# Folding the norm gain into the weights in SBUF, with split LayerNorm squares and more output banks

## The chip, the cores and the metric

The kernel runs on the 8 cores of one Trainium2 chip. Each core computes 4096 tokens of the sequence by itself, with 128 tokens before them as a halo; nothing is exchanged. The metric is the device time of the slowest core in microseconds.

## What is computed

Four residual layers over x of shape (2, 16384, 1024), and a final RMSNorm. Even layers are a convolution module ("conv"), odd layers a causal pooling mixer ("pool"); each has a gate path z.

```python
for i in range(4):
    hn = rmsnorm(h, norm_g[i])          # x * rsqrt(mean(x^2) + eps) * g
    j = i // 2
    if i % 2 == 0:                      # conv: a, b, z = split(hn @ w_in[j], 3)
        u = a * sigmoid(b)
        u = causal_depthwise_conv31(u) + dw_b
        u = layernorm(u)                # mean and variance over the 1024 channels
        y = (silu(u) * silu(z)) @ w_out[j]
    else:                               # pool: u, z = split(hn @ w_in[j], 2)
        d = causal_mean(u, w=2|4|8|16 by channel group) - u
        y = ((grouped(d, w_grp[j]) + b_grp) * scale * silu(z)) @ w_out[j]
    h = h + y
return rmsnorm(h, final_g)
```

## The kernel before

**Layout and order.** Channels lie on the 128 partitions in 8 groups (q), tokens along the free axis in blocks of 128. The 33 blocks of a core are cut into five tiles of 7, 7, 7, 6 and 6 blocks; a tile's x stays in SBUF through all four layers. A tile is cut into groups of two blocks (256 tokens). Tile 0 has groups of 1, 2, 2, 2 blocks, tiles 1 and 2 of 2, 2, 2, 1, tiles 3 and 4 of 2, 2, 2. An *item* is one group in one layer, a *step* is all the items of one layer in one tile: 20 steps of four or three items, then the tile's final norm and stores.

**The engines' queues.** The program writes out each engine's instructions in order (classes `_Q`, `_Res`). Dependencies are by name: `hn`, `gt3`, `ps5`, `WA0` to `WA15`, `WB0` to `WB12`. Only TensorE is taken to run in order with itself; on the other engines an instruction that reads or writes what its predecessor wrote also waits for that predecessor's semaphore.

**Weights.** WA holds a conv layer (w_in as 8 x 3072 columns, then w_out), WB a pool layer (w_in as 8 x 2048 columns, w_grp, w_out), both bf16, one buffer each. After the last output projection of step s `after_phase5` queues the load for step s + 2 into the same buffer in pieces of 2048 columns (16 for WA, 13 for WB); `pump`, called between units of the in-projection, issues them on GpSimd's queue, two at a time. All loads of a buffer count on one semaphore. The conv taps (Wd) are built at the start, stored to DRAM and loaded again for each conv group, on GpSimd's queue too.

**An item** goes through five phases:
- `phase1a` (`rms_stage`): ScalarE squares x into hnb, TensorE sums it by a matmul with ones (PSUM bank 6), ScalarE takes the root into st_a.
- `phase1b` (`hn_stage`, L307): VectorE takes the reciprocal of st_a and makes hnb = x * gain * st_a in 8 instructions, one for each q.
- `phase2` (L369): the in-projection. A conv item has 8 units of three groups of 8 matmuls (a, b, z) into banks 0, 1, 4 and 2, 3, 5; ScalarE does Tanh on b and Silu on z, VectorE the product into ub. A pool item has 2 units a block (uT, 512 columns, banks 0, 1, 4, copied out by ScalarE) and then 8 units for z. After each unit `pop` takes a share of a list `fill`: the list is spread so that it is empty two units before the end.
- `phase3` (L438): conv: SyncE copies shifted rows of ub into Rb by DMA, TensorE does 32 tap matmuls for each q into banks 4 and 5 in turn, ScalarE evacuates with the bias into vb (L484); one Square of all of vb into gtb (L489); two sums by matmuls with ones. Pool: matmuls with the pooling matrix PM into banks 4, 5, 7, 6, evacuations into vb (L516), then the group matmuls into banks 0 to 3, evacuated by ScalarE into gtb (L530).
- `phase4_steps` (L535): the list of steps for `fill`: for conv a chain of statistics and ten steps of normalise, Silu, times gate (11 in all), for pool two multiplications. Then `phase5`: the output projection, 8 groups of 8 matmuls into banks 7 and 5 in turn, each added to x by VectorE (L327).

**The pipeline.** The main loop over items i does: phase3(i), phase2(i+1) with fill = phase4(i), phase5(i) with phase1a(i+2) in its middle (ahead of the fifth output group), phase1b(i+2). So TensorE's in-order stream is: conv or pooling of i, in-projection of i+1, half of the output projection of i, the sum for the norm of i+2, the other half. ScalarE's order follows the same program: the evacuations of i+1 mixed with the steps of i, then the Square of i+2.

**The start.** Both weight buffers are queued and issued, then x of tile 0 is loaded, and item 0 goes through phases 1a, 1b and 2.

Of the kernel before, what the change touches and what calls it, by code (L numbers as in the profile page):

```python
# [13 lines left out]
NQ = 8  # L14
# [153 lines left out]
def build_program():  # L168
# [10 lines left out]
    with ExitStack() as es:  # L179
# [54 lines left out]
        def slot(b, h, N):  # L234
            return ps[b][:, h * 256:h * 256 + N]

        def pcol(c):
            return prm[:, c:c + 1]
# [68 lines left out]
        def hn_stage(L, k0, nb, xres):  # L307
            N = 128 * nb
            DVE.op(lambda q: q.reciprocal(out=st_a[:, 0:N], in_=st_a[:, 0:N]), reads=["st_a"], writes=["st_a"])  # L309
            for qq in range(NQ):  # L310
                DVE.op(lambda q, qq=qq: q.scalar_tensor_tensor(  # L311
                    out=hnb[:, qq, 0:N].rearrange("p (b t) -> p b t", b=nb),
                    in0=x_sb[:, k0:k0 + nb, qq, :], scalar=pcol(P_GAIN + L * 8 + qq),
                    in1=st_a[:, 0:N].rearrange("p (b t) -> p b t", b=nb),
                    op0=ALU.mult, op1=ALU.mult),
                    reads=xres + ["st_a", "prm"], writes=["hn"])

        def outproj_stage(Wt, wres, base, k0, nb, xres, mask_halo, mid=None):
            N = 128 * nb
            for dq in range(NQ):  # L320
                if dq == 4 and mid is not None:
                    mid()
                b, h = (7 if dq % 2 == 0 else 5), 0
                PE.mm_group([dict(out=slot(b, h, N), lhsT=Wt[:, base + eq * 1024 + dq * 128: base + eq * 1024 + dq * 128 + 128],
# [113 lines left out]
        def phase3(it, mid):  # L438
# [9 lines left out]
            if it.kind == "conv":  # L448
# [14 lines left out]
                for qq in range(NQ):  # L463
# [14 lines left out]
                    for kk in range(16):  # L478
                        for m in range(2):
# [5 lines left out]
                                                                 bias=pcol(P_DWB + j * 8 + qq), scale=1.0),  # L485
                           reads=[f"ps{4 + par}", "prm"], writes=[f"v{qq}"])
                vres = [f"v{q}" for q in range(NQ)]
                gres = [f"gt{q}" for q in range(NQ)]
                ACT.op(lambda q: q.activation(out=gtb[:, :, 0:N], in_=vb[:, :, 0:N], func=AF.Square),  # L489
                       reads=vres, writes=gres)  # L490
                PE.mm_group([dict(out=slot(6, 0, N), lhsT=ones[:], rhs=vb[:, q, 0:N], start=(q == 0), stop=(q == NQ - 1))
# [157 lines left out]

        queue_weights("A", 0)  # L650
        if nlay > 1:
            queue_weights("B", 0)
        pump(1000)
        load_x(0)
# [6 lines left out]
        for i, it in enumerate(items):  # L661
            nxt = items[i + 1] if i + 1 < len(items) else None
            nxt2 = items[i + 2] if i + 2 < len(items) else None
            phase3(it, lambda: None)
            fill = phase4_steps(it)
            if nxt is not None:
                phase2(nxt, fill)
# [101 lines left out]
```

How the kernel before makes its waits and increments, by code:

```python
    def replay(self, q):  # L154
        for it in self.prog:
            if it[0] == "w":
                q.wait_ge(it[1], it[2])
            elif it[0] == "i":
                ins = it[1](q)
                if it[2] is not None:
                    ins.then_inc(it[2], it[3])
            else:
                ins = q.matmul(**it[1])
                if it[2] is not None:
                    ins.then_inc(it[2], it[3])
```

## Time and profile before

| | |
|---|---|
| median of 2 runs | 3377.8 us (3351.7 and 3404.0) |
| the profiled execution | 3345.5 us |
| span of its slowest core (all cores: 3318.0 to 3344.0) | 3344.0 us |
| mean granted TensorE clock, all cores | 0.918 to 0.927 |
| TensorE busy (matmul) | 2566.1 us, 77% |
| ScalarE busy | 1375.5 us, 41% |
| VectorE busy | 1205.9 us, 36% |
| GpSimd busy | 553.0 us, 17% |
| chain that ended last | PE 56%, DMA 15%, DVE 9%, SP's queue 5%, ACT 5%, issue 5% |

The profile is of one execution, on the slowest core. PE is TensorE, DVE VectorE, ACT ScalarE, POOL GpSimd, SP SyncE. A group of instructions is named by its line, engine, operation and tiles; L163 is the helper through which all matmuls go, so matmuls are told apart by their tiles. "Idle before" is the time that the engine stood still just before an instruction, and the name behind the arrow is what ended that. In a timeline a row is a run of equal instructions: start, how long, what, how many. Average busy shares mix phases with different limits, so the stretches around an edit have to be looked at by themselves. "PEclk" is the granted TensorE clock, 1.00 being 2.4 GHz and 0.50 being 1.2 GHz.

### The profile page before, as it was taken

The page shows a single profiled execution, that of the slowest core. Times are in us where ns is not written, and L with a number is a line of the kernel's source. Part 1 is how long each engine was busy: PE and PEld are TensorE (multiplying, and loading weights), DVE is VectorE, ACT ScalarE, POOL GpSimd, SP SyncE. Part 2 cuts the span into 40 slices and gives each one's busy share as a digit, 9 for nine tenths or more (in the row PEclk, how much of TensorE's full clock was granted, in tenths as well). Part 3 has the DMA queues.
Part 4 walks back from the last instruction along what each step waited for, and adds up shares of the span by engine and source line. Part 5 has one row for each costly group of instructions (what it writes and reads, how often), then busy time and mean ns, then how long its engine had stood idle before and what let it go on. Part 6 is the DMA issues. An engine that isn't in the chain of part 4 may idle for free.

```text
span 3344.0 us, 71642 instructions; the slowest of 8 cores (3318.0 to 3344.0 us)
## 1 busy us (share of the span) xinstructions
PE 2566.1 (77%) x27016; PEld 2104.7 (63%) x27016; DVE 1205.9 (36%) x2714; ACT 1375.5 (41%) x2631; POOL 553.0 (17%) x971
## 2 busy tenths in 40 slices
PE   0169796978598987784879877857897885988786
PEld 0168565855486676663866776647766764867665
DVE  0124332434243333434343243342433333433244
ACT  0134452544244543552445444533543452444344
POOL 9011102110111112101121112111103111111110
PEclk9889898989798999996999999979998997999998
DMA  4953538354833655258346363674268269255721
GB/s 140 187 132 90 102 74 184 84 110 89 190 98 91 111 117 153 73 107 205 100 121 108 88 138 117 111 164 133 70 113 192 78 124 209 73 113 118 151 67 45
DMA packets 195313, 398.62 MB, mean 119 GB/s; under 512 B 46240, under 2 KB 107680, under 8 KB 193056
## 3 DMA queue, kind: packets, MB, share of 16 engines
q0 software_dynamic: 87984, 303.49, 42.7%
q1 hardware_dynamic: 106992, 90.55, 9.4%
q8 instruction: 222, 3.64, 0.4%
q14 instruction: 115, 0.94, 0.1%
HBM read 473.59 MB, written 25.17 MB: 149 GB/s over the span
## 4 chain that ended last, share of the span: by engine, by line
PE 56%; DMA 15%; DVE 9%; SPq 5%; ACT 5%; issue 5%; POOL 2%; another core or an unknown queue 1%; DVEq 0%; ACTq 0%; POOLq 0%
PE ps L163 56%; DMA Rb<-ub 7%; SPq L473 5%; DMA Wd<-wds 5%; DVE hnb L311 3%; DMA out<-x_sb 2%; ACT gtb L489 2%; DVE x_sb L354 1%; POOL Wd L258 1%; DVE st_a L309 1%; DVE st_a L352 1%; ACT vb L484 1%; ACT L432 1%; DVE st_c L561 1%
## 5 line engine op out<-in xcount | busy, mean ns | idle before, releaser
L163 PE MATMUL ps<-hnb,WA 128*128 128x256 bf16 (+1 forms) x6912 | 727.4, 269 | 116.9 <-DMA WA<-wa 50.1
L163 PEld LDWEIGHTS ps<-hnb,WA 128*128 128x128 bf16 x6912 | 642.8, 100 | 198.3 <-issue 122.3
L163 PE MATMUL ps<-Rb,Wd 128*64 128x256 bf16 (+1 forms) x6912 | 424.5, 286 | 304.1 <-DMA Rb<-ub 165.5
L163 PEld LDWEIGHTS ps<-Rb,Wd 128*64 128x64 bf16 x6912 | 389.4, 121 | 338.0 <-issue 336.6
L327 DVE TENSOR_TENSOR x_sb<-x_sb,ps 128x256 f32<-128x256 f32 (+1 forms) x576 | 229.6, 399 | 709.1 <-PE ps L163 704.4
L405 DVE SCALAR_TENSOR_TENSOR ub<-tmp,ps 128x256 bf16<-128x256 f32 (+1 forms) x288 | 114.4, 398 | 932.3 <-ACT tmp L402 713.5
L484 ACT ACTIVATE vb<-ps,prm_sb 128x256 bf16<-128x256 f32 (+1 forms) x288 | 131.8, 458 | 774.5 <-PE ps L163 774.5
L163 PE MATMUL ps<-WB,hnb 128*128 128x512 bf16 x1056 | 264.4, 414 | 40.9 <-DVE hnb L311 37.7
L457 POOL DMA_DIRECT2D Wd<-wds x432 | 229.7, 541 | 361.7 <-PE ps L163 355.0
L311 DVE SCALAR_TENSOR_TENSOR hnb<-x_sb,prm_sb,st_a 128x256 bf16<-128x256 f32 (+1 forms) x576 | 266.1, 462 | 62.9 <-DVE st_a L309 2.2
L163 PE MATMUL ps<-hnb,WB 128*128 128x256 bf16 (+1 forms) x2304 | 253.0, 269 | 30.9 <-ACT szb L432 30.3
L163 PE MATMUL ps<-gtb,WB 128*128 128x256 bf16 (+1 forms) x2304 | 252.4, 267 | 16.3 <-DVE gtb L545 14.5
L163 PEld LDWEIGHTS ps<-hnb,WB 128*128 128x128 bf16 x2304 | 212.0, 100 | 74.1 <-issue 43.7
L163 PE MATMUL ps<-gtb,WA 128*128 128x256 bf16 (+1 forms) x2304 | 251.5, 266 | 7.5 <-DVE gtb L586 5.2
L412 POOL COPY hist<-ub 128x256 bf16<-128x256 bf16 x36 | 14.4, 401 | 1382.5 <-DVE ub L405 1382.5
L163 PEld LDWEIGHTS ps<-gtb,WB 128*128 128x128 bf16 x2304 | 206.8, 99 | 51.3 <-issue 19.3
L163 PEld LDWEIGHTS ps<-gtb,WA 128*128 128x128 bf16 x2304 | 204.7, 98 | 44.6 <-issue 12.0
L163 PEld LDWEIGHTS ps<-WB,hnb 128*128 128x128 bf16 x1056 | 108.8, 105 | 186.8 <-issue 88.3
L581 ACT ACTIVATE gtb<-tmp,prm_sb 128x256 bf16<-128x256 f32 (+1 forms) x288 | 167.9, 583 | 131.2 <-DVE tmp L575 128.0
L163 PE MATMUL ps<-hnb,ones 128*128 128x256 bf16 (+1 forms) x712 | 93.6, 279 | 146.6 <-ACT hnb L297 146.6
L163 PEld LDWEIGHTS ps<-hnb,ones 128*128 128x128 bf16 x712 | 67.7, 103 | 160.7 <-issue 151.7
L297 ACT ACTIVATE hnb<-x_sb 128x2048 bf16<-128x2048 f32 (+1 forms) x89 | 158.1, 1777 | 10.8 <-DVE x_sb L327 10.8
(57 smaller groups left out, 2683.4 us busy)
## 6 DMA issues: line engine op xcount, KB each, us to landing
Wd<-wds POOLq DMA_DIRECT2D x432, 256.0 KB, 4.9
WA<-wa POOLq DMA_DIRECT2D x160, 512.0 KB, 28.9
WB<-wb POOLq DMA_DIRECT2D x130, 512.0 KB, 27.6
uT<-wds POOLq DMA_DIRECT2D x144, 256.0 KB, 5.9
Rb<-ub SPq DMA_DIRECT2D x480, 36.0 KB, 3.5
x_sb<-x SPq DMA_DIRECT2D x33, 512.0 KB, 10.8
Rb<-ub SPq DMA_DIRECT2D x480, 34.0 KB, 3.9
out<-x_sb SPq DMA_DIRECT2D x15, 1024.0 KB, 11.0
```

Source lines behind the costliest of these rows:

```text
L163: ins = q.matmul(**it[1])
L258: POOL.op(lambda q, wp=wp, dwc=dwc: q.tensor_tensor(out=Wd[wp][:], in0=prm[:, P_ID:P_ID + 64].unsqueeze(1).to_broadcast([128, 32, 64]), in ...
L297: ACT.op(lambda q: q.activation(out=hnb[:, :, 0:N].rearrange("p q (b t) -> p b q t", b=nb), in_=xview(k0, nb), func=AF.Square), reads=xres ...
L309: DVE.op(lambda q: q.reciprocal(out=st_a[:, 0:N], in_=st_a[:, 0:N]), reads=["st_a"], writes=["st_a"])
L311: DVE.op(lambda q, qq=qq: q.scalar_tensor_tensor(out=hnb[:, qq, 0:N].rearrange("p (b t) -> p b t", b=nb), in0=x_sb[:, k0:k0 + nb, qq, :], ...
L327: DVE.op(lambda q, dq=dq, b=b, h=h: q.tensor_tensor(out=x_sb[:, k0:k0 + nb, dq, :], in0=x_sb[:, k0:k0 + nb, dq, :], in1=slot(b, h, N).rear ...
L405: DVE.op(lambda q, ti=ti, abk=abk, qq=qq: q.scalar_tensor_tensor(out=ub[:, qq, H:H + N], in0=tmp[ti][:, 0:N], scalar=1.0, in1=slot(abk, 0, N),
L457: POOL.dma_group(d_wdld[wp], [lambda q, wp=wp, widx=widx, hf=hf: q.dma_start(out=Wd[wp][:, 16 * hf:16 * hf + 16, :].rearrange("p a b -> p ...
L473: fns.append(lambda q, i=i, m=m, rs=rs, qq=qq: q.dma_start(out=Rb[rs][64 * i:64 * i + 64, m, 16 * i:H + N], in_=ub[64 * m:64 * m + 64, qq, ...
L484: ACT.op(lambda q, par=par, qq=qq: q.activation(out=vb[:, qq, 0:N], in_=slot(4 + par, 0, N), func=AF.Identity, bias=pcol(P_DWB + j * 8 + q ...
L489: ACT.op(lambda q: q.activation(out=gtb[:, :, 0:N], in_=vb[:, :, 0:N], func=AF.Square), reads=vres, writes=gres)
L581: ACT.op(lambda q: q.activation(out=gtb[:, qq, 0:N], in_=tmp[ti][:, 0:N], func=AF.Silu, bias=pcol(P_LNB + j * 8 + qq), scale=pcol(P_LNG + ...
```

## The change

Four edits. `hn_stage` no longer multiplies by the gain: two tensor_tensor instructions over four q each multiply x by st_a, broadcast over q. The gain is multiplied into the rows of w_in in SBUF instead: `scale_steps` gives 8 ScalarE Copy instructions in place, one for each q of the contraction, over 3072 (WA) or 2048 (WB) columns, with the gain column as scale. Each names all the pieces of its buffer as read and written. At the start WA is loaded and scaled, then WB, before the first item. In the loop, when the item whose phase2 comes next is the last of its step, all pending loads are issued and the 8 copies for the following step are appended to `fill`. The first two steps' weights are scaled at the start, the other 18 in the loop, in nine WA and nine WB sets. In the conv phase3 the one Square is replaced by 8 Squares from PSUM, each right behind its evacuation. The output projection uses banks 7, 5, 0, 1, 2, 3, 7, 5.

```diff
         def hn_stage(L, k0, nb, xres):
-            for qq in range(NQ):
-                DVE.op(lambda q, qq=qq: q.scalar_tensor_tensor(
-                    out=hnb[:, qq, 0:N].rearrange("p (b t) -> p b t", b=nb),
-                    in0=x_sb[:, k0:k0 + nb, qq, :], scalar=pcol(P_GAIN + L * 8 + qq),
-                    in1=st_a[:, 0:N].rearrange("p (b t) -> p b t", b=nb),
-                    op0=ALU.mult, op1=ALU.mult),
-                    reads=xres + ["st_a", "prm"], writes=["hn"])
+            for hq in range(2):
+                DVE.op(lambda q, hq=hq: q.tensor_tensor(
+                    out=hnb[:, 4 * hq:4 * hq + 4, 0:N].rearrange("p q (b t) -> p b q t", b=nb),
+                    in0=x_sb[:, k0:k0 + nb, 4 * hq:4 * hq + 4, :],
+                    in1=st_a[:, 0:N].rearrange("p (b t) -> p b t", b=nb).unsqueeze(2).to_broadcast([128, nb, 4, 128]),
+                    op=ALU.mult),
+                    reads=xres + ["st_a"], writes=["hn"])
+
+        def scale_steps(kind, L):
+            Wt, wres, C = (WA, WA_RES, 3072) if kind == "A" else (WB, WB_RES, 2048)
+
+            def mk(kq):
+                def step():
+                    ACT.op(lambda q: q.activation(out=Wt[:, kq * C:(kq + 1) * C], in_=Wt[:, kq * C:(kq + 1) * C],
+                                                  func=AF.Copy, scale=pcol(P_GAIN + L * 8 + kq)),
+                           reads=wres + ["prm"], writes=wres)
+                return step
+            return [mk(kq) for kq in range(NQ)]
...
-                b, h = (7 if dq % 2 == 0 else 5), 0
+                b, h = (7, 5, 0, 1, 2, 3, 7, 5)[dq], 0
...
+                    ACT.op(lambda q, par=par, qq=qq: q.activation(out=gtb[:, qq, 0:N], in_=slot(4 + par, 0, N), func=AF.Square,
+                                                                 bias=pcol(P_DWB + j * 8 + qq), scale=1.0),
+                           reads=[f"ps{4 + par}", "prm"], writes=[f"gt{qq}"])
...
-                ACT.op(lambda q: q.activation(out=gtb[:, :, 0:N], in_=vb[:, :, 0:N], func=AF.Square),
-                       reads=vres, writes=gres)
...
         queue_weights("A", 0)
+        pump(1000)
+        for st_ in scale_steps("A", 0):
+            st_()
         if nlay > 1:
             queue_weights("B", 0)
-        pump(1000)
+            pump(1000)
+            for st_ in scale_steps("B", 1):
+                st_()
         load_x(0)
...
             fill = phase4_steps(it)
+            if nxt is not None and nxt.kind != "final" and nxt.last_of_step:
+                si_ = step_list.index((nxt.t, nxt.L))
+                if si_ + 1 < len(step_list) and si_ + 1 >= 2:
+                    t2_, L2_ = step_list[si_ + 1]
+                    pump(1000)
+                    fill = fill + scale_steps("A" if L2_ % 2 == 0 else "B", L2_)
             if nxt is not None:
                 phase2(nxt, fill)
```

## Rows read from the trace of the kernel before

**Rows 1.** The page: the span, and the DMA issues (KB each, median us to landing).

```profile
span 3344.0 us, 71642 instructions; the slowest of 8 cores (3318.0 to 3344.0 us)
...
Wd<-wds POOLq DMA_DIRECT2D x432, 256.0 KB, 4.9
```

**Rows 2.** Tiles WB, then WA: what ended TensorE's idle time (us, times).

```profile
  DVE hnb L311: 37.7, 20
...
  DVE hnb L311: 46.8, 8
```

**Rows 3.** Table of waits: who waited for whom, us, times, longest.

```profile
PE ps L163 <- ACT gtb L489: 31.9, 36, 1.0
```

**Rows 4.** Timeline of a two-block conv item: start, us, engine, line, what, count.

```profile
1630.19 1.91 ACT L297 ACTIVATE hnb<-x_sb 128x2048 bf16<-128x2048 f32 x1
...
1640.12 4.62 DVE L311 SCALAR_TENSOR_TENSOR hnb<-x_sb,prm_sb,st_a 128x256 bf16<-128x256 f32 x8
```

**Rows 5.** Instruction groups, shapes apart: count, then busy us, mean ns, idle before.

```profile
L311 DVE SCALAR_TENSOR_TENSOR hnb<-x_sb,prm_sb,st_a 128x256 bf16<-128x256 f32 x480 | 232.4, 484 | 52.0 <-DVE st_a L309 2.0
...
L484 ACT ACTIVATE vb<-ps,prm_sb 128x256 bf16<-128x256 f32 x240 | 114.1, 475 | 648.8 <-PE ps L163 648.8
...
L516 ACT ACTIVATE vb<-ps 128x256 bf16<-128x256 f32 x240 | 73.1, 403 | 66.0 <-PE ps L163 65.7
...
L489 ACT ACTIVATE gtb<-vb 128x2048 bf16<-128x2048 bf16 x30 | 57.3, 1911 | 2.7
...
L489 ACT ACTIVATE gtb<-vb 128x1024 bf16<-128x1024 bf16 x6 | 6.3, 1057 | 0.6
...
L332 DVE TENSOR_TENSOR x_sb<-x_sb,prm_sb 128x1024 f32<-128x1024 f32 x4 | 4.9, 1225 | 0.4
```

**Rows 6.** Windows: length, busy us of PE, PEld, DVE, ACT, POOL, PEclk, DMA.

```profile
1782.40:1784.50 2.10, 2.04 (x5) 0.73 (x6) 1.21 (x2) 0.00 (x0) 2.10 (x5) 0.50 1.02 215
1789.96:1798.67 8.71, 8.55 (x75) 7.08 (x74) 0.00 (x0) 4.63 (x11) 0.00 (x0) 1.00 1.04 160
1846.60:1851.00 4.40, 3.31 (x56) 3.12 (x54) 0.00 (x0) 3.19 (x10) 0.00 (x0) 1.00 0.00 0
1628.35:1630.19 1.84, 1.84 (x19) 1.66 (x17) 1.26 (x4) 1.65 (x7) 0.00 (x0) 1.00 0.07 9
```

**Rows 7.** Timeline of a two-block pool item, TensorE and ScalarE.

```profile
1782.46 8.48 PE L163 MATMUL ps<-WB,hnb 128*128 128x512 bf16 x32 [1.64 <-DVE hnb L311]
...
1789.36 0.60 ACT L422 ACTIVATE uT<-ps 128x512 bf16<-128x512 f32 x1 [1.19 <-PE ps L163]
...
1798.67 1.90 ACT L297 ACTIVATE hnb<-x_sb 128x2048 bf16<-128x2048 f32 x1
...
1801.60 1.04 PE L163 MATMUL ps<-hnb,ones 128*128 128x256 bf16 x8
```

**Rows 8.** WA load of tile 3's first pool step; then its last item's in-projection.

```profile
L286 POOL DMA_DIRECT2D WA<-wa x16: 533/603/666, 2419.4 to 2427.2; - x16
...
DMA to landing us min/median/max: 6.9/27.6/46.3
...
2455.58 7.07 PE L163 MATMUL ps<-WB,hnb 128*128 128x512 bf16 x32 [1.62 <-DVE hnb L311]
```

**Rows 9.** The start: WB load, item 0's norm, in-projection and first convolution.

```profile
L289 POOL DMA_DIRECT2D WB<-wb x13: 666/716/766, 74.5 to 80.8; - x13
...
DMA to landing us min/median/max: 61.8/78.4/94.3
...
81.37 1.06 ACT L297 ACTIVATE hnb<-x_sb 128x1024 bf16<-128x1024 f32 x1
...
85.44 3.54 DVE L311 SCALAR_TENSOR_TENSOR hnb<-x_sb,prm_sb,st_a 128x128 bf16<-128x128 f32 x8 [0.17 <-DVE st_a L309]
...
133.77 12.27 PE L163 MATMUL ps<-hnb,WA 128*128 128x128 bf16 x192 [50.07 <-DMA WA<-wa]
...
176.86 4.87 PE L163 MATMUL ps<-Rb,Wd 128*64 128x128 bf16 x96 [27.47 <-DMA Wd<-wds]
```

## Prediction

> **What bounds the kernel now.** I read the page first, then the groups of instructions with shapes kept apart, then the table of waits, and last the timelines of the last item of a step, because that is where the change puts its new work. The profiled execution took 3345.5 us for a span of 3344.0 [rows 1]; all sums below start from 3345.5. The two plain runs shown are 3351.7 and 3404.0, so the profiled execution is like the faster of them and 1% under their median. The chain that ended last is mostly TensorE, and in the middle of a step TensorE runs without a gap. So a microsecond counts only if it makes TensorE wait, or ends a wait of it. Two such waits lie near the edits: for the normalised activations hnb, 37.7 us in 20 waits before the pool in-projection and 46.8 us in 8 before the convolution's [rows 2], and for the big Square ahead of the LayerNorm sums, 31.9 us in 36 waits [rows 3]. ScalarE is the engine to watch: it works in program order, and its evacuations of PSUM, its Square for the next item's norm and now the weight copies share one queue.
>
> **Part 1, hn_stage.** Eight scalar_tensor_tensor of 256 elements become two tensor_tensor of 1024 with st_a broadcast. The eight take 4.62 us from first to last [rows 4], while eight times 0.484 is 3.87 [rows 5]; the difference over seven gaps says that an instruction that waits for its own predecessor adds 0.1 us. The nearest row for the new form is the f32 tensor_tensor of 1024 elements at 1.225 us [rows 5]. Two of them and one gap are 2.55 us, so an item saves 2.07 us. It is worth only what TensorE waited: of the twenty waits before the pool in-projection four are near 2.9 and the rest about 1.64, as the one of [rows 7]. Cut by 2.07 each at most, they give 4 x 2.07 + 16 x 1.6 = 34 and 8 x 2.07 = 17, 51 us. After a wait of 1.64 us the granted clock was 0.50, that is 1.2 GHz [rows 6], and the 32 matmuls of 512 columns took 8.48 us [rows 7] against 7.07 after an equal wait elsewhere, where they ran at the warm rate [rows 8]. Where the wait vanishes, that 1.4 us comes back; I count ten places, 14 us. Gain 65 us. The lower bound is 40 (no clock regained, something else late by then), the upper 90.
>
> **Part 2, LayerNorm square.** The single Square of 2048 elements, 1.911 us, goes; each convolution tile gets its own Square from PSUM beside its evacuation (0.475 us, [rows 5]). ScalarE then works about 0.95 us for each convolution group of 32 matmuls, and TensorE has another bank for the group between, so the bank is free in time. The last Square ends half a microsecond after the last evacuation, while the first LayerNorm sum still runs. The 31.9 us [rows 3] go: gain 32 us, between 20 and 35.
>
> **Part 3, output projection banks.** TensorE hardly waits between output groups now, and most of what waits there is for the pooling matmuls that follow, whose banks 5 and 7 stay last in the new order too. I count nothing. The cover is that banks 0 to 3 are free early; the copies of part 4 take that cover away, and it is in their price.
>
> **Part 4, the weight scaling.** The gain must be multiplied into the input projection after every load. That is eight ScalarE copies for a set, each over 2048 columns (pool, WB) or 3072 (convolution, WA), for 20 sets: two at the start, and 18 (nine of each) put into the fill list of the last item of a step. The nearest row is a bf16 ScalarE instruction of 2048 elements at 1.911 us, and 1024 take 1.057, so the slope is 0.834 ns an element and 3072 make 2.765 [rows 5]. The copy has its scale in a per-partition column; an evacuation with such a column took 0.475 against 0.403 without [rows 5], which is 0.07. Every copy also reads and writes all of WA or WB by name, so it waits for its predecessor, 0.1 more. A WB copy is 2.08 and a set 16.7 us; a WA copy is 2.94 and a set 23.5 us. No row shows the copy itself; the bounds are the bare 1.911 (a set 15.3) and twice the gap (17.5).
>
> What is queued behind them is the point: the Tanh and Silu evacuations of the item in hand, then the Square for the item after it. TensorE has three banks of each kind ahead, then stops, and in the middle of the output projection it waits for that Square.
>
> Convolution set, in the last pool item. Copies start after the third uT evacuation, at 1789.96 in the item of [rows 7]. From there to the Square at 1798.67 ScalarE was busy 4.63 of 8.71 us [rows 6], so it had 4.1 idle; and the Square ended 1.0 before TensorE wanted it (1798.67 + 1.90 against 1801.60, [rows 7]). The set holds TensorE up by 23.5 - 4.1 - 1.0 = 18.4 us. In a one-block item ScalarE has only 1.2 idle (3.19 of 4.40, [rows 6]): 21.3 us. In the short steps of tiles 3 and 4 (three items) the copies also come before their data. The last WA piece is issued at 2427.2 and lands 46.3 later, 2473.5; the last item starts at 2455.58 and its third evacuation leaves about 7.5 us later (as in [rows 7]), at 2463.1 [rows 8]. ScalarE stands 10.4 us more with everything queued behind it: 28.8. There are two sets of the first kind (tile 0), four of the second (tiles 1, 2), three of the third: 36.8 + 85.2 + 86.4 = 208 us.
>
> Pool set, in the last convolution item. The 19 fill steps are now dealt over six units, so ScalarE's work for the previous item's normalisation moves ahead of the Tanh and Silu of two units, 1.1 us; from the end of the last such Silu to the Square at 1630.19 [rows 4] it was busy 1.65 of 1.84 [rows 6], idle 0.2, and I take the same 1.0 of slack. 16.7 + 1.1 - 0.2 - 1.0 = 16.6, taken for all nine: 149 us. WB has 13 pieces against WA's 16, its load is issued an item or more ahead as well, and convolution items last longer, so I take it as landed.
>
> After each of the 18 stalls TensorE comes back at 1.2 GHz, as after the wait in [rows 6, 7]: 1.4 us each, 25 us.
>
> The short steps also swallow what part 1 gives their first two items, because the landing of WA does not move: 3 x 2 x 2.5 = 15 us of the 65.
>
> **Part 5, the start.** TensorE now starts the first item when WA is in, at 133.77 [rows 9]. In the changed order ScalarE scales WA (to 157.2), waits for WB, whose last piece is issued at 80.8 and takes 94.3, that is 175.1, and scales it until 191.8. Only then comes the first item's Square. From that Square (81.37) to the last hnb (88.98) it was 7.6 us, less 2 by part 1: TensorE starts at 197.4, 64 later. But part of this was lost anyway: the first convolution waited until 176.86 for taps queued behind WB [rows 9]. Those loads follow the projection (12.3) and a copy on GpSimd, so they are now issued at about 211 with a free queue and land in 4.9 [rows 1], so the convolution begins at 216: net 39 us. Bounds 30 and 64.
>
> **Sum.** 208 + 149 + 25 + 39 - (65 - 15) - 32 = +339 us; 3345.5 + 339 = 3684 us, 10% slower.
>
> **Rivals.** Copies at two elements a cycle. The slope of 0.834 would halve, a WB copy would be 1.23 and a WA copy 1.66, the sets 9.8 and 13.3 us; 9 x 6.9 + 9 x 10.2 = 154 us less, 3530 us. Against it: the bf16 rows, 1.911 and 1.057 for 2048 and 1024 elements [rows 5], which are in a form that could have had it. The Trainium skill, page "VectorE: DVE Perf Modes", section on the TRN2 errata, gives ScalarE from SBUF to SBUF as 224 plus elements over an acceleration factor of 2 or 4, in cycles of 1.2 GHz. By that rule 2048 elements at factor 2 would take 1.04 us, as an estimate from the page; this trace disagrees with its 1.911.
>
> Copies hidden (the one that ends on the other side). If TensorE were never held, only the start would be paid: 3345.5 + 39 - 65 - 32 = 3288 us, not slower. It decides where ScalarE's idle time behind the first copy is at least the set's length: 4.1 against 23.5, and 0.2 against 16.7 [rows 6]. The whole stretch would have to be three times as long.
>
> Stalls that cost more than themselves. If each of the 18 stalls keeps the clock at 1.2 GHz through the rest of the output projection and delays the tap loads of the next convolution, 4 us each instead of 1.4 seem possible: 47 us more, 3731 us. For it: taps are issued only once the last ub is written, and the cover is a few microseconds.
>
> **How the numbers follow.** The forecast 0.70, dearer stalls 0.15, half-price copies 0.11, hidden copies 0.04. The range goes from 3570 (gains at their upper bounds, the sets at 15.3 and 22.1, no clock loss) to 3750 (the start at 64, longer gaps, dearer stalls) and leaves the last two cases out. About 2% is what a measurement of this kernel can tell from no change. Faster by over 2% needs more than the hidden case: 0.02; within 2%: 0.03; slower: 0.95.
>
> **What would show it.** ScalarE's busy time should rise by some 10 x 23 + 10 x 16 = 390 us, with copies of about 2.0 and 2.8 us. TensorE should have 18 new idle stretches of 10 to 25 us ending on ScalarE, in the last item of a step, and the first in-projection should begin near 197. The waits for the big Square should be gone and those for hnb small. I am wrong if the copies are short, if TensorE runs on through them, or if a wait that stood there anyway (taps, weights) shrinks by as much.

## The result, and the profile after

The changed kernel took 3622.34 us at the median of 11 runs, against 3349.23 us at the median of 10 for the kernel before. The ratio is 1.0832, with a 95% interval from 1.0815 to 1.0849: slower by 8.3%. On the 3345.5 us of the profiled execution before, that is +278 us, or 3624. The forecast was +339, or 3684; its range, 3570 to 3750, holds the result. In some runs one die of the chip ran disturbed; each ratio below is over undisturbed runs, measured beside the kernel before on the same chip, and it is the ratio that counts where a median seems to say otherwise.

The page of the kernel after, its span and its engines' busy time, then the shares of the chain that ended last by line:

```profile
span 3616.5 us, 71047 instructions; the slowest of 8 cores (3604.4 to 3616.5 us)
...
PE 2600.1 (72%) x26980; PEld 2146.1 (59%) x27016; DVE 1106.7 (31%) x2282; ACT 1781.3 (49%) x3043; POOL 553.2 (15%) x971
...
PE ps L163 45%; DMA Rb<-ub 6%; SPq L484 4%; DMA Wd<-wds 4%; DMA WA<-wa 4%; ACT WA L323 3%; ACT WB L323 3%; DMA out<-x_sb 2%; DVE x_sb L365 1%; DVE tmp L584 1%; DMA prevT<-uT 1%; ACT gtb L542 1%; DVE st_c L573 1%; ACT hnb L297 1%
```

ScalarE's busy time went up from 1375.5 us on the page of before to 1781.3, and the copies are now links of that chain. The groups of instructions, shapes apart, of the new lines (count, then busy us, mean ns, idle before and what ended it):

```profile
L323 ACT ACTIVATE WA<-WA,prm_sb 128x3072 bf16<-128x3072 bf16 x80 | 228.5, 2856 | 41.6 <-DMA WA<-wa 40.6
L323 ACT ACTIVATE WB<-WB,prm_sb 128x2048 bf16<-128x2048 bf16 x80 | 160.0, 2000 | 20.0 <-DMA WB<-wb 14.9 <-ACT WB L323 0.4
L311 DVE TENSOR_TENSOR hnb<-x_sb,st_a 128x1024 bf16<-128x1024 f32 x120 | 147.0, 1225 | 13.1 <-DVE st_a L309 1.6
L498 ACT ACTIVATE gtb<-ps,prm_sb 128x256 bf16<-128x256 f32 x240 | 112.1, 467 | 0.0
...
L163 PE MATMUL ps<-Rb,Wd 128*64 128x256 bf16 x5760 | 369.2, 289 | 238.7 <-DMA Rb<-ub 115.7 <-DMA Wd<-wds 102.9 <-ACT gtb L498 11.1
...
L163 PE MATMUL ps<-gtb,ones 128*128 128x256 bf16 x240 | 31.1, 273 | 0.0
```

The copies are busy for 388.5 us (390 forecast). The two-instruction hnb takes 1225 ns each where the eight took 484 each [rows 5], and the Squares from PSUM 467. The table of waits after (who waited for whom, us, times, longest):

```profile
PE ps L163 <- ACT hnb L297: 272.0, 35, 191.6
...
PE ps L163 <- ACT szb L443: 172.4, 76, 19.1
...
PE ps L163 <- DVE gtb L598: 57.7, 30, 7.4
...
PE ps L163 <- DVE hnb L311: 32.7, 6, 8.1
...
PE ps L163 <- ACT gtb L498: 12.0, 11, 1.3
```

Two waits of before shrank. The wait for hnb was 84.8 us in 29 over the whole run before, of which 37.7 and 46.8 are in [rows 2]; 32.7 us are left. The 31.9 us in 36 for the big Square [rows 3] are gone: the LayerNorm sum that waited for it (ps<-gtb,ones) now has no idle time before it. The 12.0 us in 11 for the small Squares of L498 are another wait: there the tap matmuls (ps<-Rb,Wd) stand until a Square has read their bank. Against that, TensorE waits 172.4 us in 76 for the Silu evacuations szb of L443, where it waited 30.3 in 39 before. The longest wait, 191.6 us, is the start (before: 82.7, and then 50.1 for WA). Next, the start itself (start us, us, engine, line, what, count, idle before):

```profile
135.41 23.48 ACT L323 ACTIVATE WA<-WA,prm_sb 128x3072 bf16<-128x3072 bf16 x8
173.78 16.65 ACT L323 ACTIVATE WB<-WB,prm_sb 128x2048 bf16<-128x2048 bf16 x8 [14.88 <-DMA WB<-wb]
190.34 1.04 ACT L297 ACTIVATE hnb<-x_sb 128x1024 bf16<-128x1024 f32 x1
...
196.02 13.22 PE L163 MATMUL ps<-hnb,WA 128*128 128x128 bf16 x192 [3.38 <-DVE hnb L311]
...
216.29 3.78 PE L163 MATMUL ps<-Rb,Wd 128*64 128x128 bf16 x64 [3.69 <-DMA Wd<-wds]
```

WA is scaled, ScalarE waits for WB with nothing else it may do, scales it, and only then takes the Square of the first item. TensorE starts at 196.02 (before: 133.77 [rows 9]; forecast: 197.4) and reaches the first convolution at 216.29 (before: 176.86; forecast: 216). No copy in the loop waits for WB; the 14.88 us here are the only such wait.

### The profile page after: what moved, and what is told of

Read it like the earlier page. It is cut to its first block, busy times and chain, and to the rows that moved or that the text cites. A ratio compares the mean times of both kernels' runs of the same rounds, so it can differ in the third digit from the quotient of the medians.

```text
span 3616.5 us, 71047 instructions; the slowest of 8 cores (3604.4 to 3616.5 us)
## 1 busy us (share of the span) xinstructions
PE 2600.1 (72%) x26980; PEld 2146.1 (59%) x27016; DVE 1106.7 (31%) x2282; ACT 1781.3 (49%) x3043; POOL 553.2 (15%) x971
## 4 chain that ended last, share of the span: by engine, by line
PE 45%; DMA 17%; ACT 12%; issue 9%; DVE 6%; SPq 5%; another core or an unknown queue 4%; POOL 1%; DVEq 0%; ACTq 0%; POOLq 0%
PE ps L163 45%; DMA Rb<-ub 6%; SPq L484 4%; DMA Wd<-wds 4%; DMA WA<-wa 4%; ACT WA L323 3%; ACT WB L323 3%; DMA out<-x_sb 2%; DVE x_sb L365 1%; DVE tmp L584 1%; DMA prevT<-uT 1%; ACT gtb L542 1%; DVE st_c L573 1%; ACT hnb L297 1%
## 5 line engine op out<-in xcount | busy, mean ns | idle before, releaser
L163 PE MATMUL ps<-hnb,WA 128*128 128x256 bf16 (+1 forms) x6912 | 742.1, 272 | 105.9 <-DVE gtb L598 56.3
L163 PEld LDWEIGHTS ps<-hnb,WA 128*128 128x128 bf16 x6912 | 653.1, 102 | 191.4 <-issue 117.0
L163 PE MATMUL ps<-hnb,WB 128*128 128x256 bf16 (+1 forms) x2304 | 284.2, 284 | 172.3 <-ACT szb L443 171.5
L163 PE MATMUL ps<-gtb,WA 128*128 128x256 bf16 (+1 forms) x2304 | 269.3, 278 | 69.7 <-ACT szb L420 40.1
L163 PEld LDWEIGHTS ps<-gtb,WA 128*128 128x128 bf16 x2304 | 218.6, 102 | 109.7 <-issue 77.5
L163 PE MATMUL ps<-gtb,WB 128*128 128x256 bf16 (+1 forms) x2304 | 265.6, 278 | 16.1 <-DVE gtb L557 15.1
L163 PEld LDWEIGHTS ps<-gtb,WB 128*128 128x128 bf16 x2304 | 222.0, 103 | 50.1 <-issue 18.9
L323 ACT ACTIVATE WA<-WA,prm_sb 128x3072 bf16<-128x3072 bf16 x80 | 228.5, 2856 | 41.6 <-DMA WA<-wa 40.6
L163 PE MATMUL ps<-WB,hnb 128*128 128x512 bf16 x1020 | 228.6, 382 | 14.0 <-ACT gtb L542 9.8
L309 DVE RECIPROCAL st_a<-st_a 128x256 f32<-128x256 f32 (+1 forms) x72 | 116.1, 1613 | 218.5 <-ACT st_a L303 218.5
```

Of the source, the lines that this page charges most:

```text
L163: ins = q.matmul(**it[1])
L323: ACT.op(lambda q: q.activation(out=Wt[:, kq * C:(kq + 1) * C], in_=Wt[:, kq * C:(kq + 1) * C], func=AF.Copy, scale=pcol(P_GAIN + L * 8 + ...
```

## The experiments

Each run's time is compared with the kernel before on the same chip. To say where time goes, the end of an item is taken as the last addition of its output projection to x_sb on VectorE of core 4, and the duration of each of the 72 items is compared between two kernels. "In an item" below is such a difference, of one core in one execution. The copies run during the in-projection of a step's last item. In TensorE's order the output projection of the item ahead comes behind that, so it is the item ahead whose end comes later; "an item with a WA set" or "with a WB set" is that one.

**e1_no_copies: the kernel after without part 4.** The multiplication by the norm gain is left out altogether; all else, and so parts 1 to 3, is as in the kernel after.

```diff
-            return [mk(kq) for kq in range(NQ)]
+            return []
```

> The changed kernel with the weight copies left out (the gain of the norm is then not applied anywhere, so the output lacks it); the short hnb, the split Squares and the bank order stay. The change came out 62 us below the forecast sum. Theory A (the gains were sized right at 65 + 32 = 97 us and the stalls too high): about 3349 - 97 = 3252 us. Theory B (the stalls were right and the gains too small, by the 62 us and nothing else): about 3349 - 159 = 3190 us. In either, no stall ends on a copy, and the start is as before the change.

Measured: 3237.51 us, ratio 0.9657 [0.9638, 0.9676], that is -115 us. Its table of waits:

```profile
PE ps L163 <- DVE hnb L311: 28.9, 4, 8.2
```

So the wait for hnb fell by 56 us (51 forecast), and the cores' mean granted clock rose from about 0.92 to 0.93. The gain is 115 us, with an interval from 108 to 121: neither the 97 of theory A nor the 159 of B. The whole of the loss, and more, is the copies: without them the change is 3.4% faster than before.

**e4_only_copies: the kernel before with part 4 alone.** The same 160 copies at the same places, each with a column of ones as its scale, so that the weights stay as they are.

```diff
...
+                    ACT.op(lambda q: q.activation(out=Wt[:, kq * C:(kq + 1) * C], in_=Wt[:, kq * C:(kq + 1) * C],
+                                                  func=AF.Copy, scale=one1[:, 0:1]),
+                           reads=wres + ["eps"], writes=wres)
...
```

> The kernel before with the 160 ScalarE copies of the change at the same places, scale column all ones, and nothing else changed: the price alone. Theory B (stalls sized right): 208 + 149 + 25 + 39 = 421 us more than before, 3770 us. Theory A (stalls too high by 62 us): about 3708 us. If the copies cost little by themselves and the loss came from their meeting with the split Squares or the banks, under 3600 us.

Measured: 3730.31 us, ratio 1.1145 [1.1096, 1.1193], +383 us (interval 367 to 399), where the forecast's terms for the copies with their clock term and the start make 421. In items:

```
                                  forecast      measured
WB sets, last conv item (9)       18.0 each     17.6 18.7 17.2 19.3 17.0 18.7 18.8 16.7 19.7   sum 164
WA sets, tile 0 (2)               19.8 each     15.5 15.9
WA sets, tiles 1 and 2 (4)        22.7 each     19.5 19.6 19.5 19.5
WA sets, tiles 3 and 4 (3)        30.2 each     24.9 26.1 25.5                        WA sum 186
start, end of the first item      39            43
```

164 + 186 + 43 = 393. The other 53 items of core 4 became 8 us shorter in sum (each between -3.2 and +4.1), which gives the 385 us by which its span grew. The WA sets are what was over-sized: 221 forecast, 186 measured.

**e2_only_hn, e3_only_squares, e5_only_banks: the kernel before with part 1, part 2 or part 3 alone,** each taking over that part of the diff shown ahead. e2 leaves the norm gain out.

```diff
# e2
-            for qq in range(NQ):
+            for hq in range(2):
+                DVE.op(lambda q, hq=hq: q.tensor_tensor(
...
# e3
+                    ACT.op(lambda q, par=par, qq=qq: q.activation(out=gtb[:, qq, 0:N], in_=slot(4 + par, 0, N), func=AF.Square,
...
-                ACT.op(lambda q: q.activation(out=gtb[:, :, 0:N], in_=vb[:, :, 0:N], func=AF.Square),
# e5
-                b, h = (7 if dq % 2 == 0 else 5), 0
+                b, h = (7, 5, 0, 1, 2, 3, 7, 5)[dq], 0
```

> The kernel before with the two-instruction hnb alone (the gain left out). Theory A: 65 us less than before, 3284 us, hnb waits cut from 84.8 to about 30 us. Theory B: about 100 us less, 3249 us, because every item with an hnb wait also gives back the clock it lost, and items later in the chain move too.

Measured for part 1: ratio 0.9789 [0.9734, 0.9843], -71 us (forecast 65, from 40 to 90). The interval is from 53 to 89 us and holds the forecast's 65.

> The kernel before with the eight small Squares alone. Theory A: 32 us less than before, 3317 us, the waits for the big Square gone and nothing put in their place. Theory B: 45 us less or more. A third way: the second reading of the bank delays the next convolution group, and less than 20 us is left.

Measured for part 2: ratio 0.9888 [0.9857, 0.9920], -37.5 us, with an interval from 27 to 48 (forecast 32, from 20 to 35). The wait for the big Square is gone. In its place the tap matmuls wait in 11 places until a Square has read their bank, 12.8 us in all:

```profile
PE ps L163 <- ACT gtb L487: 12.8, 11, 1.5
```

> The kernel before with the output projection in banks 7, 5, 0, 1, 2, 3, 7, 5 alone. The forecast counted nothing for it: within 5 us of before. Rival: it frees the 21.7 us that TensorE waited for VectorE's additions, up to 20 us less. The parts alone gave ratios 0.9789 (hnb) and 0.9888 (Squares), and all without the copies 0.9657, so there is room for 0.2% at most if parts add up.

Measured for part 3: ratio 0.9984 [0.9972, 0.9996], -5 us (forecast 0).

The interval is from 1 to 9 us. The three alone give -71 - 37.5 - 5 = -113.5 us, and together, in e1, -115: within the noise they add up. Together with the copies, -115 + 383 = +268, and the change has +278. The intervals of the three ratios leave that difference of 10 uncertain by some 18 us, so the total does not show whether gains are swallowed (15 forecast). On core 4 the spans add up to 1 us (-109 + 385 against +277).

**e9_half_copies: the price by length.** The kernel after, each copy over the first half of its columns; the other half of the input projection stays unscaled.

```diff
-  out=Wt[:, kq * C:(kq + 1) * C], in_=Wt[:, kq * C:(kq + 1) * C],
+  out=Wt[:, kq * C:kq * C + C // 2], in_=Wt[:, kq * C:kq * C + C // 2],
```

> The changed kernel with each copy over half its columns (1536 and 1024), so that only half of the weights get the gain; count, places and waits of the 160 copies stay. If the price is the length of the set less ScalarE's idle time, a set gets shorter by 8 x 0.834 ns x the columns left out: 10.2 us (WA) and 6.8 us (WB), in eighteen stalls and at the start (10 there, since the WB part waits for its landing): 9 x 10.2 + 9 x 6.8 + 14 = 167 us less than the changed kernel, about 3455 us. If the price came from the waits (a semaphore for each copy, the order of the queue) rather than from the elements, little would go: 3580 us or more. If part of the price is idle time that is not used while the copies are short, the saving is under 140 us.

Measured: 3468.15 us, ratio 1.0350 [1.0309, 1.0391], some 154 to 161 us less than the kernel after (167 expected; a saving under 140, or a time of 3580 or more, would have spoken for another price). The groups of instructions:

```profile
L323 ACT ACTIVATE WA<-WA,prm_sb 128x1536 bf16<-128x1536 bf16 x80 | 126.1, 1576 | 42.4 <-DMA WA<-wa 41.4
L323 ACT ACTIVATE WB<-WB,prm_sb 128x1024 bf16<-128x1024 bf16 x80 | 91.7, 1147 | 30.8 <-DMA WB<-wb 25.7 <-ACT WB L323 0.4
```

A WA copy is 2856 - 1576 = 1280 ns shorter, a set 10.2 us; the items with a WA set became 9.3 to 10.8 us shorter. A WB copy is 853 ns shorter, a set 6.8; those items became 4.2 to 11.9 shorter, 7.7 at the mean. So what comes off a set comes off the hold of TensorE, one for one within that scatter, in both kinds of item. The start gave 5 us at the end of the first item of core 4, where 14 had been counted. Doing the copies only half leaves the kernel still slower than before.

**e6_start_moved: the start.** The kernel after, with the first WB set not ahead of the first item but behind its gating (phase3 of item 0).

```diff
-            for st_ in scale_steps("B", 1):
-                st_()
...
+        bscale = scale_steps("B", 1)
...
+            if i == 0:
+                for st_ in bscale:
+                    st_()
```

> The changed kernel with one thing moved: the first WB set (8 copies) stands behind the first item's convolution in ScalarE's order instead of ahead of the first item. If the start costs what the forecast said (39 us, most of it ScalarE standing for WB's landing with item 0 behind it), item 0 starts its in-projection near 165 instead of 196, its convolution near 178 instead of 216, and the copies then hold the second in-projection for about 8 to 10 us: 25 to 30 us less than the changed kernel, about 3595 us. If the start was bound by the landing of WB and the taps anyway, nothing changes.

Measured: ratio 1.0807 [1.0785, 1.0828], against 1.0832 for the kernel after: 8 us less, with the two intervals overlapping, where 25 to 30 were expected. That expectation failed, and the timeline of core 4 says how:

```profile
164.59 13.43 PE L163 MATMUL ps<-hnb,WA 128*128 128x128 bf16 x192 [3.38 <-DVE hnb L311]
...
184.92 3.62 PE L163 MATMUL ps<-Rb,Wd 128*64 128x128 bf16 x64 [2.72 <-DMA Wd<-wds]
...
204.98 16.66 ACT L323 ACTIVATE WB<-WB,prm_sb 128x2048 bf16<-128x2048 bf16 x8
...
224.25 15.07 PE L163 MATMUL ps<-hnb,WA 128*128 128x256 bf16 x120 [10.36 <-DVE st_c L567]
```

TensorE starts at 164.59 in place of 196.02, as expected. The convolution begins at 184.92, where 178 was expected. The same 16.7 us of copies then stand in front of what the second in-projection needs, which waits 10.4 us. At the end of the first item three cores (4, 0 and 7) were 19.2, 20.5 and 17.4 us ahead of the kernel after, half of the 37 us that the kernel after is late there against before. At the end of the run core 4 still had 17 of them and core 0 none (it ended 3 us later), while core 7 was 51 us ahead. The time is that of the slowest core. What spreads the cores so is not settled.

**e7_copies_on_dve: the same places, another engine.** The kernel after, with the copies as VectorE's tensor_scalar.

```diff
-                    ACT.op(lambda q: q.activation(out=Wt[:, kq * C:(kq + 1) * C], in_=Wt[:, kq * C:(kq + 1) * C],
-                                                  func=AF.Copy, scale=pcol(P_GAIN + L * 8 + kq)),
+                    DVE.op(lambda q: q.tensor_scalar(out=Wt[:, kq * C:(kq + 1) * C], in0=Wt[:, kq * C:(kq + 1) * C],
+                                                     scalar1=pcol(P_GAIN + L * 8 + kq), scalar2=None, op0=ALU.mult),
```

> The changed kernel with the same 160 copies at the same places in the program, on VectorE (tensor_scalar) instead of ScalarE. Theory: what costs is the queue that the evacuations share, so a queue that is nearly idle in pool items takes most of the price away; only the start (landing of WB, about 27 us), the landing of WA in three steps (VectorE's additions stand behind it, 5 to 10 us each) and a few us in each convolution set stay. Copies of 0.7 to 1.3 us (WB) and 1.0 to 1.9 (WA), 3300 to 3340 us. Rival: TensorE is held by its dependence on the weights themselves or by the traffic of rewriting them, whatever the engine: then above 3500 us.

Measured: ratio 1.0001 [0.9953, 1.0048], which is 3346 us, just above the 3300 to 3340 expected; a rival above 3500 is out. The groups of instructions:

```profile
L323 DVE TENSOR_SCALAR WA<-WA,prm_sb 128x3072 bf16<-128x3072 bf16 x80 | 81.6, 1020 | 192.9 <-DMA WA<-wa 185.4
L323 DVE TENSOR_SCALAR WB<-WB,prm_sb 128x2048 bf16<-128x2048 bf16 x80 | 60.1, 751 | 36.4 <-DMA WB<-wb 30.8
```

The same copies take 1020 ns in place of 2856, and 751 in place of 2000, and the whole loss of 8.3% is gone; but so are all the gains of parts 1 to 3. At these places VectorE, too, waits for data with its queue behind it: 185.4 us in 4 waits for WA, most of it the start, and there TensorE begins at 183.12 on core 4, still 49 us late. On core 0, set against e1, the start costs 24 us at the end of the first item. The nine items with a WB set cost 58 (3 to 9 each), the three WA sets of the short steps 29, and the other six WA sets nothing. So WB's place behind the normalisation steps, which VectorE works at too, is the largest part.

**e8_dve_placed: the same copies where VectorE's queue has room.** From e7: the first WB set goes behind the second item's hnb, and each later WB set behind the hnb of the next item (phase1b), not into the fill; WA sets stay in the fill.

```diff
...
-                    pump(1000)
-                    fill = fill + scale_steps("A" if L2_ % 2 == 0 else "B", L2_)
+                    if L2_ % 2 == 0:
+                        fill = fill + scale_steps("A", L2_)
+                    else:
+                        late = scale_steps("B", L2_)
...
+            for st_ in late:
+                st_()
```

> As the run before, with the copies also placed where VectorE is idle: WB sets behind the hnb of the next step's first item, during the last convolution; the first WB set likewise, behind item 1's hnb; WA sets where they were. Theory: the start costs only WA's set on VectorE (about 8 us), WB sets nothing, WA sets nothing but the three that wait for the landing: 3237 + 8 + 20 = 3265 us, 2.5% under the kernel before. Rival: the WB set lengthens the wait for the weights at the step's first in-projection, 3300 us.

Measured: 3261.08 us, ratio 0.9753 [0.9734, 0.9772]: faster than both kernels, 83 us under the one before, within 4 us of what was expected. Of the 115 us that parts 1 to 3 give (e1), 83 are kept. The total is right by two misses that cancel in part: on core 4, set against e1, the start costs nothing where 8 was expected (the first convolution waits for its taps anyway, at 176.66), and the three short steps cost 31 where 20 was. There a WA set leaves the item 7.2 to 8.6 us longer than before the change, 10.2 to 10.8 longer than in e1, because it waits for its landing with the item's additions to x_sb queued behind it (core 4):

```profile
2387.57 8.91 DVE L323 TENSOR_SCALAR WA<-WA,prm_sb 128x3072 bf16<-128x3072 bf16 x8 [17.60 <-DMA WA<-wa]
...
2396.96 3.47 PE L163 MATMUL ps<-gtb,WB 128*128 128x256 bf16 x16 [8.47 <-DVE x_sb L338]
```

**e10_dve_mid: those three sets four additions later.** From e8, in the three short steps the WA set goes behind the first four additions of the output projection and the next item's Square.

```diff
...
+            def mid_(nxt2=nxt2, midc=midc):
+                phase1a(nxt2)
+                for st_ in midc:
+                    st_()
```

> As the run with the copies placed on VectorE, with the WA sets of the three short pool steps moved behind the first four additions of the output projection. There VectorE now stands 17.6 us for WA's landing with all eight additions behind the copies, and TensorE waits 8.5 us for a bank. With half of the additions ahead, the four left must only be done before the pooling matmuls in banks 5 and 7: TensorE resumes near the end of the copies plus four additions instead of in the middle of the output projection. Theory: 2 to 4 us less for each of the three, 6 to 12 us in all, 3250 to 3255 us. Rival: the hnb behind them comes later by as much and takes it back: no difference.

Measured: 3260.78 us, ratio 0.9732 [0.9697, 0.9767]. The three items became 2.5, 3.2 and 2.6 us shorter on core 4, as expected. The total can't be told from e8's, and the 3250 to 3255 us expected for it were not reached. The hold did not vanish; it moved from the output projection to the pooling matmuls behind it:

```profile
2391.97 8.91 DVE L323 TENSOR_SCALAR WA<-WA,prm_sb 128x3072 bf16<-128x3072 bf16 x8 [1.21 <-DMA WA<-wa]
...
2402.93 0.27 PE L163 MATMUL ps<-PM,uT 128*128 128x128 bf16 x1 [8.17 <-DVE x_sb L338]
```

## Why the prediction was right, and which terms were off

**The mechanism.** The forecast was that copies in ScalarE's queue hold up TensorE for the length of a set less ScalarE's idle time and TensorE's slack, and that this outweighs every gain. e1 and e4 show the two halves apart, -115 and +383 us, and e9 shows that the hold follows a set's length. The rival in which the copies are hidden (3288) falls with e4; it needed a stretch at least as long as a set. The rival of half-price copies (3530) falls with the rows of L323: 2856 - 2000 = 856 ns for 1024 elements more, 0.836 ns an element, the full slope, where that rival had half of it. The Trainium skill, page "VectorE: DVE Perf Modes", section on the TRN2 errata, divides ScalarE's elements by an acceleration factor of 2 or 4; with 2, the estimate by it was 1.04 us for 2048 elements. The row has 2.000, so the measurement decides against that factor for a bf16 copy here. The dearer stalls (3731) fall as well: no kind of set cost more than forecast by over 0.3 us, taking the mean.

**Parts 1 to 3.** Alone, part 1 (71 against 65) and part 2 (37.5 against 32) can't be told from their forecasts, since each interval holds the forecast. Part 3, taken as nothing, gives 5, so the cover named there (TensorE hardly waits between output groups) was nearly, but not quite, complete. Their sum is clear of noise: 115 in e1 against 97. The term that was too small is the clock that part 1 gives back. The matmuls of 512 columns, on the page of before and on that of e1:

```profile
L163 PE MATMUL ps<-WB,hnb 128*128 128x512 bf16 x1056 | 264.4, 414 | 40.9 <-DVE hnb L311 37.7
...
L163 PE MATMUL ps<-WB,hnb 128*128 128x512 bf16 x1056 | 236.6, 382 | 10.7 <-ACT uT L433 5.6
```

They take 28 us less, where 14 was counted. The forecast counted ten places. On core 5 of before 19 of the 30 two-block in-projections took 8.4 to 9.2 us, at a mean granted clock of 0.76 to 0.84, and the other eleven 7.07 at 1.00; in e1 on the same core 28 took 7.07. Part 2's step has a small hole the other way. The forecast said that the bank is free in time, and in 11 places it is not (12.8 us in e3). Why e3 gains 37.5 all the same was not followed.

**The start.** Forecast 39. At the first convolution of the kernel after it is 39.4 (216.29 against 176.86); at the end of the first item it is 43 in e4 and 36.6 in the kernel after. The first in-projection came 1.4 us earlier than forecast, the convolution 0.3 later.

**The pool sets (WB).** Forecast 16.6 and 1.4 for the clock, 162 us; measured 164 in e4. One set of a one-block item of the kernel after, TensorE and ScalarE:

```profile
2179.49 4.09 ACT L323 ACTIVATE WB<-WB,prm_sb 128x2048 bf16<-128x2048 bf16 x2
...
2183.80 6.19 ACT L323 ACTIVATE WB<-WB,prm_sb 128x2048 bf16<-128x2048 bf16 x3
...
2190.20 6.19 ACT L323 ACTIVATE WB<-WB,prm_sb 128x2048 bf16<-128x2048 bf16 x3
2190.46 1.44 PE L163 MATMUL ps<-gtb,WA 128*128 128x256 bf16 x8 [2.18 <-ACT szb L420]
...
2196.93 1.93 ACT L297 ACTIVATE hnb<-x_sb 128x2048 bf16<-128x2048 f32 x1
2197.16 3.57 PE L163 MATMUL ps<-gtb,WA 128*128 128x256 bf16 x16 [5.26 <-ACT szb L420]
...
2200.52 1.36 PE L163 MATMUL ps<-hnb,ones 128*128 128x256 bf16 x8
```

The copies run from 2179.49, the evacuations of this item's gating are between them, and TensorE is let in piece by piece. The path is not quite the forecast's: what TensorE stands for here are evacuations ahead of the Square, in banks that the output projection wants, and the norm's sum at 2200.52 does not wait for the Square, which ended at 2198.86. The sum of the term fits, but it is a sum: whether the 1.4 us for the clock are in it, or the crowding ahead of the gating (the waits for gtb of L598, 57.7 us in 30 after against 10.0 in 15 before), was not told apart.

**The convolution sets (WA): the term that was mis-sized.** 221 us with the clock, measured 186. A one-block item of the kernel after shows three reasons:

```profile
1224.08 2.85 ACT L323 ACTIVATE WA<-WA,prm_sb 128x3072 bf16<-128x3072 bf16 x1
1226.95 1.28 ACT L443 ACT_TABLE_LOAD   x1
1228.24 0.28 ACT L443 ACTIVATE szb<-ps 128x128 bf16<-128x128 f32 x1
1228.42 2.85 ACT L323 ACTIVATE WA<-WA,prm_sb 128x3072 bf16<-128x3072 bf16 x1
1231.16 0.27 ACT L443 ACTIVATE szb<-ps 128x128 bf16<-128x128 f32 x1
1231.35 2.85 ACT L323 ACTIVATE WA<-WA,prm_sb 128x3072 bf16<-128x3072 bf16 x1
...
1234.30 5.80 ACT L323 ACTIVATE WA<-WA,prm_sb 128x3072 bf16<-128x3072 bf16 x2
...
1249.17 1.91 ACT L297 ACTIVATE hnb<-x_sb 128x2048 bf16<-128x2048 f32 x1
```

First, the evacuations cost nothing on top. From one copy to the next with a Silu evacuation between them is 1231.35 - 1228.42 = 2.93 us. Two copies with nothing between take 5.80, so the second starts 5.80 - 2.85 = 2.95 after the first, and the eight at the start give the same. A copy starts some 0.09 us behind its predecessor's end anyway, and the 0.27 us evacuation, which starts 0.1 before that end, fits in. The forecast added ScalarE's 3.19 us of other work [rows 6] to the 23.5 of the set, 26.7 us; the stretch from the first copy to the Square is 1249.17 - 1224.08 = 25.1, that is 23.5 and a table load of 1.28 and the last Silu. That is 1.6 too much. Second, the slack, in a one-block item of the kernel before:

```profile
1851.00 1.90 ACT L297 ACTIVATE hnb<-x_sb 128x2048 bf16<-128x2048 f32 x1
...
1854.09 1.04 PE L163 MATMUL ps<-hnb,ones 128*128 128x256 bf16 x8
```

The Square ends at 1852.90, 1.2 us before TensorE wants it, where 1.0 was taken.

Third, the 1.4 us for the clock are not paid. In the windows of the kernel after (length; busy us of PE, PEld, DVE, ACT, POOL; granted clock of TensorE) the slow stretch lies inside the hold:

```profile
1224.08:1249.17 25.09, 10.38 (x77) 7.66 (x75) 0.84 (x2) 24.97 (x19) 0.00 (x0) 0.59 0.00 0
1244.16:1251.22 7.06, 5.93 (x34) 3.96 (x33) 1.69 (x4) 6.92 (x6) 0.00 (x0) 0.67 0.00 0
1252.09:1255.75 3.66, 3.66 (x36) 3.23 (x33) 1.26 (x3) 1.76 (x2) 0.00 (x0) 1.00 0.00 0
```

While the copies run the granted clock is 0.59 on average, a mixture of the two levels. The first half of the output projection, up to 1251.22, runs at 0.67. But it would have had to wait for the Square of 1249.17 anyway, and after it still does, by 0.90 us:

```profile
1251.22 1.03 PE L163 MATMUL ps<-hnb,ones 128*128 128x256 bf16 x8 [0.90 <-ACT hnb L297]
```

From there the clock is 1.00, and the second half takes its 3.66 us for 32 matmuls. So 1.6 + 0.2 + 1.4 = 3.2 us a set, which is 22.7 less the measured 19.5. In the four us of the two sets of tile 0 the same reasons are likely, but they were not taken apart. For the three short steps the forecast had ScalarE 10.4 us idle before its data. In e4 it was 7.5 to 9.7 us on core 4:

```profile
2726.34 2.85 ACT L325 ACTIVATE WA<-WA,one 128x3072 bf16<-128x3072 bf16 x1 [8.44 <-DMA WA<-wa]
```

In the kernel after it was more, 14.1 us at most and 40.6 in 3, because parts 1 and 2 bring TensorE to that place sooner and the landing does not come sooner with it: 27.8, 27.2 and 29.6 us in these items, against 24.9 to 26.1 in e4. Without copies (e1) the same three items are 1.6 to 3.2 us shorter than before, so in them some 16 us of the gains are swallowed, close to the 15 forecast. On core 4 the start and the other items give about as much back, which is why its spans add up all the same; what does so was not followed.

**The miss in one line.** 339 - 278 = 61 us: 38 are the copies' price (421 against 383, nearly all in the WA sets), 18 the gains (97 against 115), and the rest, about 5, is within the noise of e4 (16 us either way). Both misses push the same way. The range's ends were not worked out from what they name: with the gains at their upper bounds, the sets at 15.3 and 22.1 and no clock loss the low end is 3606, not 3570. The result is inside either.

**What would show it.** The forecast's signs came out but for one. It had 18 idle stretches of TensorE of 10 to 25 us each. Only the three short steps have one (18.2 to 19.1 us); elsewhere each evacuation between two copies frees one group of matmuls, so the hold is sliced into pieces of at most 7.4 us (76 waits make the 172.4 us for szb). A hold is read from the distance between the ends of items, not from the longest wait.

## What to carry to other kernels

Work that saves a busy engine a little per instruction by moving a factor into the weights has to be paid again at each load of the weights; count the elements on both sides, and ask which engine's queue stands between the two. Price a block in an in-order queue as its length, less the idle time of that engine, less the slack of the one that waits, and charge the cold clock only for work that runs after the hold's end, as in the item followed here. Where such a block has to be, put it on the engine that does the type fast and at a place where its data has landed and its queue is not the one waited for: the same 160 instructions cost 383 us at one place and on one engine, and some 32 (0.9753 against 0.9657) at another.

## What the runs showed of the chip

- ScalarE does a bf16 copy at the full price of an element: 2000 ns for 2048 and 2856 for 3072, 0.836 ns each. VectorE's tensor_scalar with a per-partition scalar does the same in 751 and 1020 ns, 0.26 ns each more.
- The scale column costs about 0.09 us: 2.000 against 1.911 for a Square of the same size without one [rows 5]. The Trainium skill, page "ScalarE: Activation LUTs", section "What ACT_TABLE_LOAD costs", states about 93 ns for each such operand; the trace agrees, with 89 ns between these two rows.
- Between two ScalarE copies of which the second waits for the first, an independent evacuation of 0.27 us is free: 2.93 us from copy to copy with it, 2.95 without.
- A short wait of TensorE can cost more than itself: pool in-projections of 32 matmuls behind a wait of 1.4 to 3.0 us mostly took 8.4 to 9.2 us at a mean granted clock of 0.76 to 0.84, against 7.07 at 1.00.
- A low granted clock (0.59 and 0.67 of full in the windows above) need not cost time: it counts only in matmuls that nothing else holds.
